# Maxima of an attention job turned in one transpose and spread by blocks on VectorE

## The edit

For full and fox jobs one transpose turns all four columns into four rows of 128, on partitions 0 to 3. A new step on VectorE, `mneg`, multiplies each by -1 and by a 4x4 identity widened by blocks, and so writes rows 64 to 67 of `qa` with each row in its own block of 128 columns and zeros elsewhere. `ka` has four rows of ones in place of one, and the second score matmul contracts 68 rows in place of 65. In the plan the step stands behind the first maximum that follows the transpose. Band jobs keep the four transposes and the ScalarE copy.

```diff
@@ attention
-        for step in at_unit.get(g, []) + slots.get(g, []):
+        spread = [("mneg", *x[1:]) for x in at_unit.get(g, []) if x[0] == "mrow"]
+        ahead = slots.get(g, [])
+        for step in at_unit.get(g, []) + ahead[:1] + spread + ahead[1:]:
             p.add(*step)
...
@@ TensorE, mrow
-                for i in range(4):
-                    x = e.transpose(ps[0:1, bank, tile_of(i)], AB[kind].mx[job_no(kind, h, n) % 3][:, i:i + 1], ident[:, :])
+                columns = AB[kind].mx[job_no(kind, h, n) % 3]
+                if kind == "band":
+                    for i in range(4):
+                        x = e.transpose(ps[0:1, bank, tile_of(i)], columns[:, i:i + 1], ident[:, :])
+                else:
+                    x = e.transpose(ps[0:4, bank, 0:P], columns[:, 0:4], ident[:, :])
...
@@ TensorE, scores
-                    e.wait_ge(s["row"], no("mrow", kind, h, n))
+                    e.wait_ge(*row_made(kind, h, n))
...
+                rows = 65 if kind == "band" else 68
...
-                    x = e.matmul(o, A.ka[kb][0:65, keys], A.qa[b][0:65, q], start=False, stop=not masked, skip_group_check=True)
+                    x = e.matmul(o, A.ka[kb][0:rows, keys], A.qa[b][0:rows, q], start=False, stop=not masked, skip_group_check=True)
...
@@ ScalarE, mrow (the rest of it, for band alone)
-                e.wait_ge(s["rowt"], m)
-                q_free(job)
-                e.activation(A.qa[b][64:65, :], ps[0:1, aux_bank("mrow", kind, h, n), :], ACT.Copy, scale=-1.0).then_inc(s["row"], 1)
                 if kind == "band":
-                    e.wait_ge(s["row"], m)
+                    e.wait_ge(s["rowt"], m)
+                    q_free(job)
+                    e.activation(A.qa[b][64:65, :], ps[0:1, aux_bank("mrow", kind, h, n), :], ACT.Copy, scale=-1.0).then_inc(s["row_b"], 1)
+                    e.wait_ge(s["row_b"], m - 16)
...
@@ VectorE
+            def spread_maxima(kind, h, n):
+                if kind != "band":
+                    job = job_no(kind, h, n)
+                    e.wait_ge(s["rowt"], no("mrow", kind, h, n))
+                    q_free(job)
+                    turned_max = ps[0:4, aux_bank("mrow", kind, h, n), 0:P].unsqueeze(1).to_broadcast([4, 4, P])
+                    own_block = ident[0:4, 0:4].unsqueeze(2).to_broadcast([4, 4, P])
+                    e.scalar_tensor_tensor(AB[kind].qa[job % 3][64:68, :].rearrange("p (a b) -> p a b", a=4), turned_max, -1.0, own_block,
+                                           ALU.mult, ALU.mult).then_inc(s["row"], 1)
```

More of the change, by code:

```diff
@@ L85 @@
     "at_set vt aux kk_hi kk_cp kk_lo q_hi q_cp q_lo mx_mm mcol rowt row sink_f sink_h sink_l sink_mm "
-    "sc p_exp val ln_r inv div "
+    "row_b sc p_exp val ln_r inv div "
     "sel_in g_act g_vec g_tr g_cols st_hi st_lo sel_made sums_one k_tr k_made v_tr v_made m_mm e_made s_mm wgt wr_mm qp_made "
@@ L185, in attention @@
             p.add(*step)
+            if step[0] == "mrow":
+                p.add("mneg", *step[1:])
     p.add("sc", *jobs[0], 0)
@@ L809, in aux_no, with row_made @@
             return before(step, "vprep", "max") + 1
+        def row_made(kind, h, n):
+            m = no("mrow", kind, h, n)
+            return (s["row_b"], m - 16) if kind == "band" else (s["row"], m if kind == "full" else m - 16)
         def aux_emptied(step):
@@ L817, in aux_emptied @@
                 return s["g_cols"], G_COLS[AUX[i][1]]
-            return (s["row"], no(*AUX[i])) if AUX[i][0] == "mrow" else (s["aux"], aux_no(*AUX[i]))
+            return row_made(*AUX[i][1:]) if AUX[i][0] == "mrow" else (s["aux"], aux_no(*AUX[i]))
         JOBS = [x[1:] for x in plan.steps if x[0] == "take"]
@@ L1361, in attend @@
                 copy(A1.v[i][:, :, 64:P], ones[:, 0:64].unsqueeze(1).to_broadcast([P, KT, 64])).then_inc(s["at_set"], 1)
-                copy(A1.ka[i][64:65, :].rearrange("p (a b) -> p a b", a=KT),
-                     ones[64:65, :].unsqueeze(1).to_broadcast([1, KT, P])).then_inc(s["at_set"], 1)
+                copy(A1.ka[i][64:68, :].rearrange("p (a b) -> p a b", a=KT),
+                     ones[64:68, :].unsqueeze(1).to_broadcast([4, KT, P])).then_inc(s["at_set"], 1)
             def k_high(kind, i, half):
@@ L2121, in vector @@
                     "h": h, "conv": conv, "rln": head_roots, "rot": rotate_heads, "vprep": vprep, "klo": k_low, "qhi": q_copy, "qlo": q_low,
-                    "max": max_unit, "mrow": mrow, "div": divide, "gate": gate,
+                    "max": max_unit, "mrow": mrow, "mneg": spread_maxima, "div": divide, "gate": gate,
                     "mk": m_keys, "wt": m_weights, "mw": m_queries, "mu": m_states, "mf": m_largest, "mg": m_divide,
@@ L2141, in set_rows @@
                 for i in range(2):
-                    for n, (t, value) in enumerate(((A.ka[i][64:65, :].bitcast(F32), 1.0), (A.v[i][:, :, 64:P], 1.0))):
+                    for n, (t, value) in enumerate(((A.ka[i][64:68, :].bitcast(F32), 1.0), (A.v[i][:, :, 64:P], 1.0))):
                         e.wait_ge(s["at_set"], done + 2 * i + n)
```

## The computation

```python
# first block: 8 heads, 2 key heads, head dimension 64
s = jnp.einsum('bkgqd,bksd->bkgqs', q_blk, kt).astype(jnp.float32) * scale
p = jax.nn.softmax(s, axis=-1).astype(vt.dtype)
return jnp.einsum('bkgqs,bksd->bkgqd', p, vt)
...
# second block: 8 causal heads
s = jnp.einsum('bhqd,bhkd->bhqk', qb, kh, preferred_element_type=jnp.float32) * scale
s = s + cb[..., None] - cum[:, :, None, :]
s = jnp.where(causal, s, -jnp.inf)
p = jax.nn.softmax(s, axis=-1)
return jnp.einsum('bhqk,bhkd->bhqd', p.astype(vh.dtype), vh)
```

## The kernel as it stood

| | |
|---|---|
| time, median of 3 runs | 2112.01 us (2108.47 to 2117.91) |
| span of the profiled execution | 2109.4 us |
| PE busy | 2028.0 us (96%) |
| DVE busy | 1102.6 us (52%) |
| ACT busy | 877.5 us (42%) |
| chain that ended last, by engine | PE 88%, DVE 5%, ACT 3%, DMA 2%, issue 2%, SPq 1% |

### Its profile

The page is one execution under the profiler, slowest core; times in us unless marked ns, Lnnn a source line. Parts: engine busy times, 40 slices in busy tenths (PEclk is TensorE's granted clock), DMA queues, the critical chain, the costliest instruction groups (busy, mean ns, idle before and its releaser), DMA issues.

```text
span 2109.4 us, 23773 instructions
## 1 busy us (share of the span) xinstructions
PE 2028.0 (96%) x9232; PEld 1581.3 (75%) x9232; DVE 1102.6 (52%) x1530; ACT 877.5 (42%) x1375; POOL 61.5 (3%) x115
## 2 busy tenths in 40 slices
PE   4999999999989999999999999999999999999897
PEld 1778876656777788888888888887887777776575
DVE  5685757656575655534354333346443454345645
ACT  4433345555553433223243233234424664445642
POOL 1001100000000000000000000000010000000000
PEclk9999999999999999999999999999999999999998
DMA  8335410010204555533333322333331010003043
GB/s 340 101 118 192 169 41 11 0 51 1 91 1 150 190 168 191 180 100 120 121 100 139 100 94 101 125 121 131 129 130 51 31 41 23 28 21 130 1 170 120
DMA packets 63197, 217.11 MB, mean 103 GB/s; under 512 B 6640, under 2 KB 7792, under 8 KB 62832
## 3 DMA queue, kind: packets, MB, share of 16 engines
q1 hardware_dynamic: 48944, 161.07, 22.4%
q0 software_dynamic: 14144, 54.53, 7.5%
HBM read 187.79 MB, written 25.17 MB: 101 GB/s over the span
## 4 chain that ended last, share of the span: by engine, by line
PE 88%; DVE 5%; ACT 3%; DMA 2%; issue 2%; SPq 1%; POOL 0%; DVEq 0%; ACTq 0%
PE ps L921 22%; PE ps L922 21%; PE ps L923 21%; PE ps L1055 9%; PE ps L1031 3%; PE ps L1032 2%; PE ps L998 2%; DMA w_raw<-in_weights 1%; PE ps L1013 1%; DMA cmask<-in_consts 1%; SPq L2225 1%; PE ps L1001 1%; PE ps L1143 1%; PE ps L1126 1%; PE ps L1146 0%
## 5 line engine op out<-in xcount | busy, mean ns | idle before, releaser
L921 PE MATMUL ps<-h_hi,w_hi 128*128 128x512 f32 x1504 | 598.2, 398 | 14.5 <-DVE h_lo L1710 10.8
L923 PE MATMUL ps<-h_hi,w_lo 128*128 128x512 f32 x1504 | 587.5, 391 | 0.0
L922 PE MATMUL ps<-h_lo,w_hi 128*128 128x512 f32 x1504 | 587.5, 391 | 0.0
L1677 DVE TENSOR_TENSOR w_lo<-w_raw,w_hi 128x1024 fp32r<-128x1024 f32 x222 | 271.8, 1225 | 490.9 <-ACT w_hi L1275 489.9
L1275 ACT ACTIVATE w_hi<-w_raw 128x1024 fp32r<-128x1024 f32 x222 | 234.7, 1058 | 509.6 <-DMA w_raw<-in_weights 507.7
L921 PEld LDWEIGHTS ps<-h_hi,w_hi 128*128 128x128 f32 x1504 | 284.2, 189 | 78.5 <-issue 12.5
L923 PEld LDWEIGHTS ps<-h_hi,w_lo 128*128 128x128 f32 x1504 | 283.4, 188 | 60.0
L922 PEld LDWEIGHTS ps<-h_lo,w_hi 128*128 128x128 f32 x1504 | 283.9, 189 | 58.5 <-issue 1.9
L1801 DVE TENSOR_REDUCE mh<-ps 128x1 f32<-128x512 f32 x192 | 124.7, 654 | 146.1 <-PE ps L998 69.0
L923 PE MATMUL ps<-hid_hi,w_lo 128*128 128x512 f32 x352 | 136.9, 389 | 0.0
L921 PE MATMUL ps<-hid_hi,w_hi 128*128 128x512 f32 x352 | 136.9, 389 | 0.0
(11 more groups left out here) (305 smaller groups left out, 2625.7 us busy)
## 6 DMA issues: line engine op xcount, KB each, us to landing
w_raw<-in_weights SPq DMA_DIRECT2D x222, 512.0 KB, 3.5
ada_next<-in_ada POOLq DMA_DIRECT2D x32, 512.0 KB, 4.8
ada_last<-in_ada POOLq DMA_DIRECT2D x24, 512.0 KB, 4.3
ada_first<-in_ada SPq DMA_DIRECT2D x8, 1024.0 KB, 14.8
m_scratch<-y POOLq DMA_DIRECT2D x12, 512.0 KB, 4.7
xt<-in_x SPq DMA_DIRECT2D x2, 2048.0 KB, 16.8
y<-m_scratch SPq DMA_DIRECT2D x4, 1024.0 KB, 6.1
x_again<-in_x SPq DMA_DIRECT2D x16, 256.0 KB, 3.7
```

Of the source, the lines that this page charges most:

```text
L921: e.matmul(o, w_hi[slot][:, tile_of(kw)], hi, start=start, stop=False)
L922: e.matmul(o, w_hi[slot][:, tile_of(kw)], lo, start=False, stop=False)
L923: return e.matmul(o, w_lo[slot][:, tile_of(kw)], hi, start=False, stop=stop)
L1677: return e.tensor_tensor(dst, src, hi.bitcast(F32), ALU.subtract)
```

## Timing with the edit

Run time stayed within half a per cent, up by 0.34%.

With the change the kernel takes 2118.32 us (median of 8 runs, 2115.22 to 2124.19), beside 2111.94 us before in the same sessions: a ratio of 1.0034, 95% interval 1.0024 to 1.0043. It is slower by a third of a per cent, about 7 us, and clear of noise. The profiled execution's own span went from 2109.4 to 2116.8 us.

The account below looks back on a forecast made before the run. TensorE was taken to bound both attention stages. Losses of 8 us against gains of 5.3 us and 2 to 3 us from shorter copy waits summed to about zero: 2112 us, range 2103 to 2121.

Parts of the forecast that it names:

- The mechanism: On VectorE the spread comes behind the next job's first maximum, ending near 330.9, half a microsecond behind today's ScalarE copy.
- causal jobs have portions at 0.7 of their units, so I estimate 5 of 16 there: Causal jobs: projection portions lie between at 0.7 of units, leaving an estimated 5 of 16 jobs uncovered.
- A job with nothing in between loses about 0.5 us.: Jobs without a projection portion before their scores: the late spread costs about 0.5 us each, 16 x 0.5 = 8 us.
- About 11 uncovered full jobs, from the 6.8 us of waiting: Full stage: 6.8 us of load waiting at 0.61 us each means about 11 of 16 jobs are uncovered.
- 16 covered jobs win 0.33 us each, 5.3 us: Jobs with a projection portion of eight matmuls (about 1.8 us) in between gain 0.33 us each, 5.3 us for 16.
- Waits for a late ScalarE copy shrink by 2 to 3 us: Some waits for a late ScalarE copy, as the 1.67 us one, should shrink, by 2 to 3 us in all.
- 0.33 us of TensorE for each job's three transposes, at most 10.6 us: TensorE: dropping three transposes saves some 0.33 us in each of 32 jobs, at most 10.6 us.
- 68 rows cost nothing: Second score matmul: 68 contracted rows cost nothing visible, since a matmul streams the same columns.
- The spread as long as the 0.68 us multiply: VectorE: the new spread is taken to last as long as the 0.68 us multiply from PSUM.
- The strongest way to slower, 32 x 0.5 us and 2128 us: VectorE late in nearly all 32 jobs: 16 us lost, or 2128 us; slower by over 0.5% had chance 0.12.

## Review

### Why the prediction was wrong

The main cause is the place of one instruction in VectorE's order. The rows that the first scores of a job need are made behind the next job's first maximum, so they wait for TensorE to compute that maximum's scores and for a 0.69 us reduction. With the spread moved ahead of that maximum, and nothing else altered, the kernel went from 2118.3 to 2099.7 us, under the 2111.3 us of the kernel before.

The measured times split the 7 us into three steps. With the negation moved from ScalarE to VectorE ahead of the maximum, and the old four transposes, the kernel took 2106.3 us, 5.0 us less than before. One transpose and four rows in place of these took it to 2099.7 us, another 6.5 us less. The place behind the maximum then cost 18.6 us.

The prediction said no change (2112 us, from 2103 to 2121). The time, 2118.3 us, lies in that range, and 0.34% is in the band of half a per cent that had a chance of 0.77; but the change is a slowdown clear of noise, and the forecast that loss and gain cancel is wrong. Point by point:

- *The mechanism.* The prediction named it: VectorE takes the reduction first, the rows come half a microsecond late, and jobs with no projection portion in between pay for it. The traces show this job by job, and the move of the spread alone shows that the place is what costs. The mechanism was right; the loss was put too small and the gain too large.
- *The step that failed: "causal jobs have portions at 0.7 of their units, so I estimate 5 of 16 there".* Nine causal jobs came later. Up to the last projection matmul of that stage, which in the trace of the kernel before starts at 1918.4 us, three of nine did, about as the 0.7 says. The stage runs on to about 1995 us, and there no job is covered: six of seven came later. A mean share from the plan was used where the position in the stage decides; the timeline before would have shown it.
- *A job with nothing in between loses about 0.5 us.* Mis-sized. In eight of the nine plain full jobs it was 0.55 to 0.67 us, since the reduction starts only 0.22 us earlier and not 0.33 (0.87 us after the first transpose before, 0.65 after). In five causal jobs, with a maximum over 512 columns, it was 0.95 to 0.96 us: there ScalarE's row had been ready 1.22 us after the first transpose and the scores started at 1.32, not at the 1.50 of the full jobs from which the 0.5 was taken. In all, 14.0 us were lost (6.9 full, 7.1 causal), where 8 were forecast.
- *About 11 uncovered full jobs, from the 6.8 us of waiting.* Close: 12 came later, three of them with gate or memory work in between.
- *16 covered jobs win 0.33 us each, 5.3 us.* Mis-sized too. Only eleven jobs came earlier. Eight of them won 0.02 to 0.34 us, 1.8 us together, with portions in between of nine or six matmuls (not eight).
- *Waits for a late ScalarE copy shrink by 2 to 3 us.* This term failed: the spread, behind a maximum, is late as well. The causal wait of 1.67 us became 1.50 us for the spread, and gate work in a full job (at 411.7 us) now waits 0.64 us for the spread to empty a PSUM bank. With the spread ahead of the maximum the first of these waits is 0.31 us.
- *0.33 us of TensorE for each job's three transposes, at most 10.6 us.* Right in kind: one transpose and four rows in place of four and one were worth 6.5 us with the step ahead of the maximum and 7.3 us behind it. In the traces, the first scores of the 32 jobs came 9.4 us sooner in sum with the step ahead, and 8.0 us behind it, where a waiting full job gained some 0.2 us. Why the times show less than these sums is not settled.
- *68 rows cost nothing.* Right: the 512-column matmul of the full jobs took 396 ns with 65 rows and 398 ns with 68, and its weight load 190 and 191 ns. The Trainium skill, "TensorE: Matmul & The Clock Gate", section "LDWEIGHTS (loading the stationary operand)", says that a load's time hangs on its columns and not on the contracted rows; the trace agrees.
- *The spread as long as the 0.68 us multiply.* Right: 682 ns in the median, for four rows as for one.
- *The strongest way to slower, 32 x 0.5 us and 2128 us.* It was this mechanism, in 21 jobs and not 32.

The jobs' sum (14.0 us later less 4.9 earlier, 9.1 us) is more than the measured 6 to 7 us. Low stretches of the TensorE clock, which lie elsewhere in each trace (below), can account for the difference. Up to 2.6 of the 4.9 us are such stretches inside two jobs of the kernel before; without them the jobs lost about 11.7 us. The two profiled spans are 7.4 us apart, and would be 10.9 us apart without the 3.5 us more that the kernel before lost to the low clock. This is a reckoning from one profile of each kernel, and the medians do not show it.

### What to carry to other kernels

When work moves from one engine to another, its new place in that engine's order matters as much as its duration: ask what stands ahead of it, what that waits for in its turn, and who needs the result first. Here the position of a 0.68 us instruction, one in each of 32 jobs, was worth 19 us in all. An engine that is busy only half of the time is no free place if the work that stands ahead of the urgent instruction is itself still waiting for input. And a mean share of filler work says nothing about the end of a stage, where the filler has run out.

### What the runs showed of the hardware

VectorE did not take the ready spread ahead of the reduction that was still waiting: in one full job with the change it was idle until 329.53 us and then began the reduction, though the transpose that the spread needs was done by 329.15 us. The Trainium skill, "TensorE: Matmul & The Clock Gate", table at the head of the page, calls the queues of ScalarE, VectorE and GpSimd strictly first in, first out; the trace agrees.

The profile can book a wait for a late value as "issue", or to an engine that had finished: with the change, the 1.49 us before the scores' weight load carry no releaser's name though the load starts 0.07 us after the spread's end, and in the kernel before an exponential is named where the scores started just after ScalarE's copy.

The TensorE clock fell for short stretches at different places from kernel to kernel: near 551, 603, 613, 732, 1763 and 1988 us before, and near 477, 607, 1754 and 1972 us after, leaving out the end of the kernel. After the change it fell following 16 products of 8 columns each (1.95 us together); the rows are the timeline there, and the granted clock (the third figure from the end) in stretches of 5 us:

```profile
474.16 1.95 PE L1086 MATMUL ps<-g_dec,g_sel_raw 64*128 64x8 f32 x16
...
478.51 0.63 PE L1045 MATMUL ps<-full_qa,full_ka 68*128 68x512 f32 x1
...
481.15 0.40 PE L1045 MATMUL ps<-full_qa,full_ka 68*128 68x512 f32 x1
```

```profile
470.00:475.00 5.00, 5.00 (x22) 2.96 (x20) 3.46 (x6) 3.53 (x6) 0.00 (x0) 1.00 0.01 3
475.00:480.00 5.00, 5.00 (x19) 3.50 (x20) 2.33 (x4) 1.42 (x3) 0.00 (x0) 0.73 0.00 0
480.00:485.00 5.00, 5.00 (x17) 2.84 (x16) 1.84 (x4) 1.51 (x3) 0.00 (x0) 0.93 0.00 0
```

In that stretch the matmul took 0.63 us instead of 0.40, at the lower of the clock's two levels (1.2 GHz against 2.4). The missing clock, 5 x 0.27 + 5 x 0.07, is 1.7 us. Summed in this way over all 5 us stretches from 220 to 2095 us, it is 10.3 us in the profile before and 6.8 us in the one after: shifts of some microseconds between single profiles can be this and not the change, and the comparison above therefore goes by medians and by the jobs' own intervals. The slowdown itself is not the clock's: at a granted clock of 0.992 over the whole run, three runs of the kernel before took 2108.6 to 2110.8 us and five with the change 2115.2 to 2118.7 us.
